# Mixture-of-experts blocks of 144 slots: the last 16 slots of a block are transposed as one 128x128 tile of (slot, feature tile) rows

## The diff under test

The 16 rows of 1024 features beyond slot 128 are contiguous in HBM, so they can also be read as 128 rows of 128 features, row 8 r + f for slot r and feature tile f. After the change they are loaded that way, with one 128x128 transpose; ScalarE's copy then sorts the columns (r, f) to (f, r). The groups of the other eight input transposes are two of four instead of three, with a third signal for the rest. On the way back VectorE copies each output tile in two parts, the 16 columns (stride 8 on the written side) into a collecting tile and then the 128, and one 128x128 transpose behind the last tile turns the collecting tile; ScalarE copies 128x128 once instead of 16x512 twice, and stores 128 rows of 512 bytes instead of 16 of 4096.

```diff
@@ -2079,10 +2079,10 @@
         n_e, blocks, slot0, end_e = [small[0:8, 551 + n:552 + n] for n in range(4)]
         block_cmp, block5 = small[0:8, 560:560 + MAXB], small[0:8, 600:605]
         U_TOK = lambda tt: A[:, 1024 * tt:1024 * (tt + 1)]
-        XIN, XIN_REST = A[:, 5120:6144], A[0:REST, 6144:7168]
+        XIN, XIN_REST = A[:, 5120:6144], A[:, 6144:6144 + P]
         XG = lambda f, n=1: A[:, 7168 + f * SLOTS:7168 + (f + n) * SLOTS]
-        YT = lambda m: A[:, 8320 + m * SLOTS:8320 + (m + 1) * SLOTS]
-        YO, YO_REST = A[:, 9472:10496], A[0:REST, 10496:11520]
+        YT = lambda m: A[:, 8320 + m * P:8320 + (m + 1) * P]
+        YT_REST, YO, YO_REST = A[:, 6272:6272 + P], A[:, 9472:10496], A[:, 10496:10496 + P]
         GATE_DIAG = lambda n, tt: A[:, 11520 + (NT * n + tt) * P:11520 + (NT * n + tt + 1) * P]
         HK = lambda f: B[:, f * SLOTS:(f + 1) * SLOTS]
         PICKED = lambda n, tt: U_TOK(tt) if n == 0 else B[:, 1600 + 1024 * tt:1600 + 1024 * (tt + 1)]
@@ -2226,8 +2226,13 @@
 
         hid_psum = lambda m, s: ps[m % 2][:, 512 * s:512 * s + SLOTS]
         yt_psum = lambda m: ps[2][:, 512 * (m % 2):512 * (m % 2) + SLOTS]
-        XG_GROUPS = ((0, 3), (3, 3), (6, 2))
-        xg_psum = lambda g, n=0: ps[0][:, 512 * (g % 2) + n * SLOTS:512 * (g % 2) + (n + 1) * SLOTS]
+        by_slot = lambda ap: ap.rearrange("p (r f) -> p f r", f=KD)
+        in_rest, out_rest = ps[1][:, 512:512 + P], ps[1][:, 0:P]
+        rest_hbm = slots_hbm.rearrange("s (f c) -> (s f) c", c=P)
+
+        def rest_rows(k):
+
+            return rest_hbm[bass.ds(k * (SLOTS * KD) + P * KD, P), :]
 
         def skip(e, counts):
 
@@ -2237,24 +2242,25 @@
         def slots_in(sp, k):
 
             sp.dma_start(XIN, slot_rows(k, 0, P)).then_inc(x_in.sem, 16)
-            sp.dma_start(XIN_REST, slot_rows(k, P, REST)).then_inc(x_in.sem, 16)
+            sp.dma_start(XIN_REST, rest_rows(k)).then_inc(x_in.sem, 16)
 
         def slots_to_features(pe, nth):
 
-            for g, (f0, n) in enumerate(XG_GROUPS):
-                if g == 2:
-                    pe.wait_ge(xg_cp.sem, xg_cp.at(1) + nth)
-                for f in range(n):
-                    cols = slice((f0 + f) * P, (f0 + f + 1) * P)
-                    pe.transpose(xg_psum(g, f)[:, 0:P], XIN[:, cols], ident)
-                    mm = pe.transpose(xg_psum(g, f)[:, P:SLOTS], XIN_REST[:, cols], ident[0:REST, 0:REST])
-                mm.then_inc(xg_tr.sem, 1)
+            for f in range(KD):
+                mm = pe.transpose(ps[0][:, f * P:(f + 1) * P], XIN[:, f * P:(f + 1) * P], ident)
+                if f % 4 == 3:
+                    mm.then_inc(xg_tr.sem, 1)
+            pe.transpose(in_rest, XIN_REST, ident).then_inc(xg_tr.sem, 1)
 
         def copy_features(act, nth):
 
-            for g, (f0, n) in enumerate(XG_GROUPS):
-                act.wait_ge(xg_tr.sem, xg_tr.at(g + 1) + nth)
-                act.activation(XG(f0, n), ps[0][:, 512 * (g % 2):512 * (g % 2) + n * SLOTS], ACT.Copy).then_inc(xg_cp.sem, 1)
+            xg = XG(0, KD).rearrange("p (f t) -> p f t", t=SLOTS)
+            for n in range(2):
+                act.wait_ge(xg_tr.sem, xg_tr.at(n + 1) + nth)
+                act.activation(xg[:, 4 * n:4 * n + 4, 0:P], ps[0][:, 512 * n:512 * n + 512].rearrange("p (f t) -> p f t", t=P),
+                               ACT.Copy).then_inc(xg_cp.sem, 1)
+            act.wait_ge(xg_tr.sem, xg_tr.at(3) + nth)
+            act.activation(xg[:, :, P:SLOTS], by_slot(in_rest), ACT.Copy).then_inc(xg_cp.sem, 1)
 
         with nc.Block() as block:
             @block.sync
@@ -2287,16 +2293,17 @@
                             pe.wait_ge(yt_cp.sem, yt_cp.at(m + 1) + KD * k)
                             if m == 0:
                                 pe.wait_ge(yo_cp.sem, yo_cp.at(0) + 2 * k)
-                            pe.transpose(ps[3][:, m * P:(m + 1) * P], YT(m)[:, 0:P], ident)
-                            mm = pe.transpose(ps[1][0:REST, m * P:(m + 1) * P], YT(m)[:, P:SLOTS], ident)
+                            mm = pe.transpose(ps[3][:, m * P:(m + 1) * P], YT(m), ident)
                             if m % 4 == 3:
                                 mm.then_inc(yo_tr.sem, 1)
+                            if m == KD - 1:
+                                pe.transpose(out_rest, YT_REST, ident).then_inc(yo_tr.sem, 1)
 
                         for m in range(KE):
                             if m >= 2:
                                 pe.wait_ge(hid_done.sem, hid_done.at(m - 1) + KE * k)
                             elif m == 1:
-                                pe.wait_ge(yr_cp.sem, yr_cp.at(0) + 2 * k)
+                                pe.wait_ge(yr_cp.sem, yr_cp.at(0) + k)
                             for s in range(2):
                                 wait_slab(pe, Q_MOE + 2 * m + s, turn)
                                 for f in range(KD):
@@ -2324,7 +2331,7 @@
                         to_rows(KD - 1)
                     with pe.Else():
                         pe.drain()
-                        skip(pe, [(slab_used, PER_E), (xg_tr, 3), (yo_tr, 2)])
+                        skip(pe, [(slab_used, PER_E), (xg_tr, 3), (yo_tr, 3)])
                 for tt in range(NT):
                     w = tile_w(tt)
                     if tt == 4:
@@ -2348,19 +2355,16 @@
                                 act.wait_ge(hid_done.sem, hid_done.at(max(m - 1, 0)) + KE * k)
                             act.activation(TMPH(m), hid_psum(m, 0), ACT.Silu).then_inc(silu_done.sem, 1)
                         copy_features(act, 3 * k + 3)
-                        for n in range(2):
-                            act.wait_ge(yo_tr.sem, yo_tr.at(n + 1) + 2 * k)
-                            if n == 0:
-                                act.wait_ge(y_out.sem, y_out.at(0) + 32 * k)
-                            act.activation(YO_REST[:, 512 * n:512 * n + 512], ps[1][0:REST, 512 * n:512 * n + 512],
-                                           ACT.Copy).then_inc(yr_cp.sem, 1)
-                        act.wait_ge(yr_cp.sem, yr_cp.at(2) + 2 * k)
+                        act.wait_ge(yo_tr.sem, yo_tr.at(3) + 3 * k)
+                        act.wait_ge(y_out.sem, y_out.at(0) + 32 * k)
+                        act.activation(YO_REST, out_rest, ACT.Copy).then_inc(yr_cp.sem, 1)
                         act.wait_ge(yo_cp.sem, yo_cp.at(2) + 2 * k)
                         act.dma_start(slot_rows(k, 0, P), YO).then_inc(y_out.sem, 16)
-                        act.dma_start(slot_rows(k, P, REST), YO_REST).then_inc(y_out.sem, 16)
+                        act.wait_ge(yr_cp.sem, yr_cp.at(1) + k)
+                        act.dma_start(rest_rows(k), YO_REST).then_inc(y_out.sem, 16)
                     with act.Else():
                         act.drain()
-                        skip(act, [(xg_cp, 3), (silu_done, KE), (yr_cp, 2), (y_out, 32)])
+                        skip(act, [(xg_cp, 3), (silu_done, KE), (yr_cp, 1), (y_out, 32)])
 
             @block.vector
             def _(dve):
@@ -2381,12 +2385,13 @@
                             dve.tensor_tensor(HK(m), TMPH(m), hid_psum(m, 1), ALU.mult).then_inc(hid_done.sem, 1)
                         for m in range(KD):
                             dve.wait_ge(slab_used.sem, Q_MOE + 2 * KE + m + 1 + PER_E * k)
-                            dve.tensor_copy(YT(m), yt_psum(m)).then_inc(yt_cp.sem, 1)
+                            dve.tensor_copy(by_slot(YT_REST)[:, m, :], yt_psum(m)[:, P:SLOTS])
+                            dve.tensor_copy(YT(m), yt_psum(m)[:, 0:P]).then_inc(yt_cp.sem, 1)
                             if m == 7:
-                                dve.wait_ge(yo_tr.sem, yo_tr.at(1) + 2 * k)
+                                dve.wait_ge(yo_tr.sem, yo_tr.at(1) + 3 * k)
                                 dve.wait_ge(y_out.sem, y_out.at(0) + 32 * k)
                                 dve.tensor_copy(YO[:, 0:512], ps[3][:, 0:512]).then_inc(yo_cp.sem, 1)
-                        dve.wait_ge(yo_tr.sem, yo_tr.at(2) + 2 * k)
+                        dve.wait_ge(yo_tr.sem, yo_tr.at(2) + 3 * k)
                         dve.tensor_copy(YO[:, 512:1024], ps[3][:, 512:1024]).then_inc(yo_cp.sem, 1)
                     with dve.Else():
                         dve.drain()
...
```

More of the change, by code:

```diff
@@ L2411, in build_program @@
             slab_in[n].add(16 * (PER_E // RING) * MAXB)
-        for s, n in ((silu_done, KE), (hid_done, KE), (yt_cp, KD), (yo_tr, 2), (yo_cp, 2), (yr_cp, 2), (y_out, 32)):
+        for s, n in ((silu_done, KE), (hid_done, KE), (yt_cp, KD), (yo_tr, 3), (yo_cp, 2), (yr_cp, 1), (y_out, 32)):
             s.add(n * MAXB)
```

## The computation

```python
def swiglu(x, wg, wu, wd):
    return (jax.nn.silu(x @ wg) * (x @ wu)) @ wd

def moe_swiglu(x, w_router, wg, wu, wd):
    ...
    gates = jnp.einsum('tk,tke->te', top_p,
                       jax.nn.one_hot(top_i, N_EXP, dtype=jnp.float32)).astype(x.dtype)
    out = jnp.zeros_like(xt)
    for e in range(N_EXP):
        out = out + gates[:, e:e + 1] * swiglu(xt, wg[e], wu[e], wd[e])
    return out.reshape(bsz, L, D)
```

## Where the time went without the edit

| | |
|---|---|
| median of 3 runs | 2290.11 us (2289.89 to 2290.66) |
| span of the profiled execution | 2290.3 us |
| TensorE matmul busy, whole span | 2060.7 us (90%) |
| L2305, products of the hidden layer, x3168 | 392.3 us, 287 ns each |
| L2315, products of the output, x1584 | 210.2 us, 292 ns each |
| ScalarE busy, VectorE busy, whole span | 337.8 us, 640.5 us |
| weights of the experts: slabs, KB each, us to landing | 198 of 512.0, 4.4 and 72 of 704.0, 5.8 |

### Its profile

One profiled execution on the slowest core, in us unless ns is written; L12 is line 12 of the kernel. 1 busy time (PEld: TensorE's weight loads), 2 busy tenths in 40 slices (PEclk: granted clock), 3 DMA queues, 4 the chain that ended last, 5 costly groups with the idle time before them and its releaser, 6 DMA issues. The chain is left out here.

```text
span 2290.3 us, 35732 instructions
## 1 busy us (share of the span) xinstructions
PE 2060.7 (90%) x14944; PEld 1817.6 (79%) x14944; DVE 640.5 (28%) x1117; ACT 337.8 (15%) x650; POOL 123.2 (5%) x142
## 2 busy tenths in 40 slices
PE   6988996889999999899997669499999999999686
PEld 5866992678888888777885448389999999999665
DVE  5277656320000000227215861310110011100133
ACT  2552221000000000112211110111100111001021
POOL 0001214100000000000002000100000000000100
PEclk9998998899999999999997669689999999999888
DMA  8111001112222222222221100287778777787510
GB/s 324 65 56 53 4 4 42 48 63 77 80 73 73 93 72 72 73 72 85 70 77 62 56 21 19 75 287 238 261 244 285 261 243 258 242 287 259 197 33 38
DMA packets 70976, 282.89 MB, mean 124 GB/s; under 512 B 7952, under 2 KB 9104, under 8 KB 69600
## 3 DMA queue, kind: packets, MB, share of 16 engines
q1 hardware_dynamic: 63680, 255.43, 32.9%
q0 software_dynamic: 5040, 19.02, 2.2%
q10 hardware_dynamic: 2160, 7.03, 0.9%
HBM read 255.36 MB, written 26.10 MB: 123 GB/s over the span
## 5 line engine op out<-in xcount | busy, mean ns | idle before, releaser
L189 PE MATMUL ps<-normed,ring 128*128 128x260 f32 x3264 | 724.4, 384 | 0.0
L189 PEld LDWEIGHTS ps<-normed,ring 128*128 128x128 f32 x3264 | 622.4, 191 | 97.9 <-issue 2.8
L2305 PE MATMUL ps<-proj,ring 128*128 128x144 f32 x3168 | 392.3, 287 | 5.4 <-issue 4.9
L2305 PEld LDWEIGHTS ps<-proj,ring 128*128 128x128 f32 x3168 | 390.4, 191 | 7.8 <-issue 7.2
L2315 PE MATMUL ps<-wide,ring 128*128 128x144 f32 x1584 | 210.2, 292 | 0.0
L2315 PEld LDWEIGHTS ps<-wide,ring 128*128 128x128 f32 x1584 | 204.9, 196 | 1.1
L189 PE MATMUL ps<-proj,ring 128*128 128x260 f32 x640 | 151.7, 399 | 19.4 <-PEq L1039 8.4
L189 PEld LDWEIGHTS ps<-proj,ring 128*128 128x128 f32 x640 | 127.2, 200 | 41.6 <-issue 14.0
L189 PE MATMUL ps<-wide,ring 128*128 128x260 f32 x704 | 154.6, 383 | 0.9 <-DVE wide L1341 0.9
L189 PEld LDWEIGHTS ps<-wide,ring 128*128 128x128 f32 x704 | 133.8, 190 | 21.6 <-DVE wide L1341 1.3
L2381 DVE TENSOR_TENSOR wide<-temps,ps 128x144 f32<-128x144 f32 x99 | 30.1, 304 | 369.0 <-PE ps L2305 369.0
(11 more groups left out here) (445 smaller groups left out, 1890.2 us busy)
## 6 DMA issues: line engine op xcount, KB each, us to landing
ring<-in_w_moe_gu SPq DMA_DIRECT2D x198, 512.0 KB, 4.4
ring<-in_w_moe_dn SPq DMA_DIRECT2D x72, 704.0 KB, 5.8
ring<-in_w_gu SPq DMA_DIRECT2D x44, 512.0 KB, 3.4
ring<-in_w_in_cd SPq DMA_DIRECT2D x25, 512.0 KB, 3.6
ring<-in_w_in_ab SPq DMA_DIRECT2D x22, 512.0 KB, 3.5
ring<-in_w_dn SPq DMA_DIRECT2D x16, 704.0 KB, 4.1
ring<-in_w_ple SPq DMA_DIRECT2D x16, 640.0 KB, 4.0
slots_hbm<-wide POOLq DMA_DIRECT2D x1, 9216.0 KB, 30.1
```

The lines of the kernel that those rows point to most:

```text
L189: mm = pe.matmul(dst[0:width, a:a + HALF], slab[:, k * width:(k + 1) * width], x[:, a:a + HALF], start=first and k == 0, stop=last and k = ...
L2305: mm = pe.matmul(hid_psum(m, s), slot(Q_MOE + 2 * m + s)[:, f * P:(f + 1) * P], XG(f), start=f == 0, stop=f == KD - 1)
```

## Expected

The prediction took TensorE to bound the kernel where the change acts. Input side 24 us and output side 4 us sum to 28 us, plus about 1 us of half clock, giving 2261 us, range 2254 to 2269.

## Measured

The edit saved 1.7% of the run time.

The changed kernel takes 2251.3 us (median of 4 runs, 2250.63 to 2253.89), the kernel before 2290.39 us beside it (2289.89 to 2291.32). The ratio is 0.9832, 95% interval 0.982 to 0.9844.

What follows compares the result with a forecast made beforehand.

Steps and rivals of the forecast that it cites:

- TensorE bounds the blocks: In the expert blocks TensorE is busy 69.38 of 70 us; time taken from its stream shortens the kernel unless another wait replaces it.
- Input side: Next block's input transposes: nine need about 1.0 us where sixteen took 3.42; 2.4 us less per set, 24 us in all.
- Output side: Output transposes at each block's end: 0.66 us freed less 0.20 for VectorE's extra copy, about 0.45 per block, 4 us.
- Half clock: Behind some blocks' input transposes, 22 instructions take 4.31 us, not 2.75; one or two such stretches may go, about 1 us.
- Weights as the limit: Weight stream in expert blocks: stuck at 264 GB/s, TensorE would wait as long as it saved, 2290 us; held unlikely.
- second smaller miss: Input transposes: 128x128 ones in a row could stand 0.2 us apart, giving about 2270 us.

## Review

### Why the prediction missed, and where it held

The forecast was 2261 us (2254 to 2269) and faster with 0.96; the kernel became faster, 2290.4 to 2251.3 us, by a third more than forecast. The main cause of the gain is on TensorE, which bounds the expert blocks: the eight 16-row transposes of each block's input alternated with eight 128-row ones, and each change of row count (the partitions that an operand is read from) cost 0.12 us. With the input side of the change alone a block fell from 70.83 to 68.49 us, and five stretches at half clock, which followed that slow alternation, went too. That side alone took the kernel to 2256.6 us; the whole change reached 2251.3.

- **TensorE bounds the blocks, and what leaves its stream comes off the end: right.** It was busy 69.38 of 70 us before and 69.13 after, and the period of a block fell by 2.82 us (70.83 to 68.01), the sum of what the two sides took out.
- **Input side, 2.4 us per set because each change of row count lets an instruction run out: right in size, and that the change is what costs is shown.** It measured 2.34 us per block (70.83 to 68.49 with this side alone) and 2.3 us for the set ahead of the loop. With the same sixteen transposes put in groups, 6 changes and not 16, the kernel took 2270.3 us; with sixteen that all read 128 rows, 2266.6 us. Between products in an earlier part of the kernel, which all move 260 columns, a change of row count cost some 0.2 us, so the rows cost time at an equal number of columns. That an instruction runs out at each change is not seen: the ends of matmuls in the profile are modelled.
- **Output side, 0.45 us per block, six transposes fewer less a longer wait for VectorE: right in sum.** It measured 0.44 us with this side alone and 0.48 on top of the input side, 4 us in all. The way to it was off in two places that cancel: five and not six transposes came free among the products, and the end of the block lengthened by only 0.07 us and not 0.20 (4.39 us and not 4.32 from the last tile's first product to the next block's first), since TensorE's wait for VectorE stayed at 0.25 us.
- **Half clock: this is the step that failed.** The prediction had seen one stretch of 22 products at 4.31 and not 2.75 us, guessed that one or two of them would go, and gave them 1 us; by its own rows even one is 1.6 us. There were five in nine blocks, and all five went: 5 x 1.65 = 8.2 us. The mechanism was the right one, the term was mis-sized, and a count of the groups of 4.3 us in the timeline of before would have given its upper bound. That all of them go with the alternation is shown by four runs: none was left with the input side alone, with the 16-row transposes put together, with sixteen that all read 128 rows, and with 31 dense 128-row transposes that take 3.5 us. Five were left with the output side alone, where the alternation stays. The alternation is needed and not enough: before, the half clock came in every second block only, though all nine alternate alike, and why in those stays open.
- **Weights as the limit: rightly held unlikely.** The stream went from 264 to 274 GB/s, and the one wait for a slab is 1.0 us at the first block. The second smaller miss that was named, 128-row transposes 0.2 us apart, did not come either: they stand 0.11 us apart.
- **Not foreseen: the start.** The changed kernel's trace reached the expert blocks 4.2 us earlier than that of before, through code without an edit. Nearly all of it arose in one stretch of 54 us, where the granted clock was 0.62 before and 0.78 after. Over eight traces of seven kernels this start lay between 1486.8 and 1492.2 us, in the order of the time that each had spent at half clock by then; it was 1487.0 us in a kernel that has only its input transposes edited. Two traces of the changed kernel stood 3.8 us apart at one instruction on the way. It is scatter and, as far as the traces show, no gain of the change, and it is why no median here should be read to better than some 2 us.

With five stretches in the sum, the measured terms are 25.4 + 2.3 + 8.2 = 35.9 us, which gives 2254 us, the lower edge of the range given; the rest is the start and the ends. That the time fell below the range at all is thus owed to the start as well.

### What to carry to other kernels

Keep TensorE's small and large instructions at one row count, or put those of a kind together: each change between 16 and 128 rows cost 0.12 us among the transposes here, as much as a whole 128x128 transpose (0.11 us), and some 0.2 us among products of 260 columns. Where a stretch of slow TensorE instructions stands in a dense stream, look also at the instructions behind it, and count how often the same group runs at half clock over the whole span before giving it a price. How many of them go is then still a guess: here it was all five, with each edit that ended the alternation. To attribute a gain, compare periods of the loop in the traces; the medians scatter by more than the smaller terms.

### What the runs showed of the hardware that was not expected

- Half clock set in while TensorE had no idle time that the profile shows: with the way in as before it was busy for 3.10 of 3.10 us in the alternating transposes, but its weight loads for only 1.96, and the clock of the stretch behind them was 0.64. In the dense 3.5 us of transposes, where loads are busy throughout, it stayed at 1.00.
- It did so in five of nine equal blocks: the first, third, fifth, seventh and ninth before, and the first, second, third, seventh and eighth with the output side alone, whose blocks are 0.44 us shorter. In the 54 blocks of the six traces without the full alternation it never set in behind the transposes. What picks the blocks stays open.
- Eight transposes that move 128 columns in place of 16 made the kernel some 24 us faster (2266.6 us, ratio 0.9896 to the kernel before): they read as many rows as their neighbours.
- A change between 16 and 128 rows costs 0.12 us among 128x128 transposes and some 0.2 us among products of 260 columns, so its price is not one number.
- Code that no edit touches took up to 5.4 us longer or shorter from one trace to another, in the order of the time that TensorE spent at half clock on the way (212 to 233 us).
